# Weight rows of one load in DRAM: 4 KB apart, or 16 KB apart

## What was changed

The array of the weights in DRAM gets another order. Four consecutive units stand side by side for each partition: partition 0 of units 0, 1, 2 and 3, then partition 1 of the four, and so on. A load still takes one unit, 128 rows of 4 KB, into the same slot; its rows now begin 16 KB apart, and four units share one block of 2 MB. The host writes that order. Nothing else is different.

```diff
+ROW_UNITS = 4
...
-                sp.dma_start(raw_unit(u), stream[u]).then_inc(raw_in[raw_slot[u]], 16)
+                sp.dma_start(raw_unit(u), stream[u // ROW_UNITS, :, u % ROW_UNITS, :]).then_inc(raw_in[raw_slot[u]], 16)
...
-            sp.dma_start(raw_unit(0)[:, 0:CHUNK], stream[0, :, 0:CHUNK]).then_inc(first_half, 16)
-            sp.dma_start(raw_unit(0)[:, CHUNK:], stream[0, :, CHUNK:]).then_inc(raw_in[raw_slot[0]], 16)
+            sp.dma_start(raw_unit(0)[:, 0:CHUNK], stream[0, :, 0, 0:CHUNK]).then_inc(first_half, 16)
+            sp.dma_start(raw_unit(0)[:, CHUNK:], stream[0, :, 0, CHUNK:]).then_inc(raw_in[raw_slot[0]], 16)
...
-    stream = np.empty((UNITS, P, UNIT), np.float32)
+    stream = np.empty((UNITS // ROW_UNITS, P, ROW_UNITS, UNIT), np.float32)
     for u, blocks in enumerate(stream_plan()):
         at = 0
         for name, layer, k, col, width in blocks:
-            stream[u, :, at:at + width] = w[name][layer, k * P:(k + 1) * P, col:col + width]
+            stream[u // ROW_UNITS, :, u % ROW_UNITS, at:at + width] = w[name][layer, k * P:(k + 1) * P, col:col + width]
             at += width
```

## The computation

```python
def reference(x, ...):
    for l in range(2):
        x = x + 0.5 * swiglu(rms_norm(x, ffn1_norm[l]), ffn1_w_gate[l], ffn1_w_up[l], ffn1_w_down[l])
        h = rms_norm(x, mix_norm[l])
        if l == 0:   # differential attention (4 heads) and multi-scale pooling, one input projection
            x = x + even_mixer(h, even_w_in[0], ..., even_w_out[0], ...)
        else:        # W_out( B * conv3( C * h ) ), with B, C, h = W_in h
            x = x + odd_mixer(h, odd_w_in[0], conv_w[0], odd_w_out[0])
        x = x + 0.5 * swiglu(rms_norm(x, ffn2_norm[l]), ffn2_w_gate[l], ffn2_w_up[l], ffn2_w_down[l])
    return x

def swiglu(h, w_gate, w_up, w_down):
    return (jax.nn.silu(h @ w_gate) * (h @ w_up)) @ w_down
```

## Where the time went without the edit

| what | value |
|---|---|
| time, median of 3 runs | 794.77 us (792.85 to 816.47) |
| the profiled execution: its own time | 790.63 us |
| its span, slowest of 8 cores | 788.8 us (cores 784.4 to 788.8) |
| granted TensorE clock, the 8 cores | 0.993 to 1.000 |
| PE, DVE, ACT busy | 98%, 68%, 53% of the span |
| bytes moved by one core | 171.47 MB, mean 217 GB/s |

### One profiled run, no edit

How to read it: one execution, slowest core, us unless ns; L and a number is a source line. 1 busy time by engine, 2 the same in 40 slices (tenths; PEclk the granted TensorE clock), 3 DMA queues, 4 the chain that set the end, 5 groups by cost and what they waited for, 6 DMA issues and landing times.

```text
span 788.8 us, 9188 instructions; the slowest of 8 cores (784.4 to 788.8 us)
## 1 busy us (share of the span) xinstructions
PE 770.9 (98%) x3520; PEld 568.3 (72%) x3520; DVE 537.3 (68%) x608; ACT 419.4 (53%) x529; POOL 50.8 (6%) x52
## 2 busy tenths in 40 slices
PE   8999999999999999999999989999999999999987
PEld 7888888888888888888876556675556755547774
DVE  4565454553544636446667698898898989988877
ACT  5441231322322223225565688787787778767875
POOL 2400000000000000003250110000100000000000
PEclk9999999999999999999999999999999999999998
DMA  8993222223323233231457599999999999999995
GB/s 252 343 332 123 103 97 95 87 100 107 105 83 101 86 107 107 81 107 54 151 198 227 165 333 340 327 336 324 338 333 328 342 316 345 322 344 323 336 337 161
DMA packets 48193, 171.47 MB, mean 217 GB/s; under 512 B 5759, under 2 KB 6098, under 8 KB 48148
## 3 DMA queue, kind: packets, MB, share of 16 engines
q1 hardware_dynamic: 47860, 170.57, 64.7%
q10 hardware_dynamic: 288, 0.30, 0.3%
HBM read 170.59 MB, written 0.26 MB: 217 GB/s over the span
## 4 chain that ended last, share of the span: by engine, by line
PE 77%; DVE 10%; DMA 8%; ACT 2%; issue 1%; POOL 0%; ACTq 0%; DVEq 0%; POOLq 0%
PE ps L532 15%; PE ps L531 15%; PE ps L530 15%; PE ps L537 10%; PE ps L538 10%; PE ps L539 10%; DMA raw<-stream 7%; DVE wlo L1262 3%; DVE split_more L1262 2%; PE ps L525 1%; DMA x<-x_in 1%; DVE gx L1270 1%; ACT gx L983 1%; DVE x L1335 1%; PE ps L554 1%
## 5 line engine op out<-in xcount | busy, mean ns | idle before, releaser
L928 ACT ACTIVATE whi<-raw 128x1024 fp32r<-128x1024 f32 x173 | 179.3, 1055 | 246.8 <-PE ps L532 226.2
L1262 DVE TENSOR_TENSOR wlo<-raw,whi 128x1024 fp32r<-128x1024 f32 x173 | 210.7, 1239 | 19.5 <-ACT whi L928 19.4
L530 PE MATMUL ps<-gx,whi 128*128 128x512 f32 x348 | 135.9, 391 | 0.0
L532 PE MATMUL ps<-gx,wlo 128*128 128x512 f32 x348 | 135.4, 389 | 0.0
L531 PE MATMUL ps<-gx,whi 128*128 128x512 f32 x348 | 135.4, 389 | 0.0
L1262 DVE TENSOR_TENSOR split_more<-raw,split_more 128x1024 fp32r<-128x1024 f32 x64 | 76.2, 1216 | 0.3 <-ACT split_more L928 0.2
L531 PEld LDWEIGHTS ps<-gx,whi 128*128 128x128 f32 x348 | 65.3, 188 | 13.8 <-issue 0.2
L530 PEld LDWEIGHTS ps<-gx,whi 128*128 128x128 f32 x348 | 65.3, 188 | 13.8 <-issue 0.2
L532 PEld LDWEIGHTS ps<-gx,wlo 128*128 128x128 f32 x348 | 65.3, 188 | 13.5
L928 ACT ACTIVATE split_more<-raw 128x1024 fp32r<-128x1024 f32 x64 | 66.1, 1052 | 5.8 <-PE ps L539 3.1
L530 PE MATMUL ps<-h,whi 128*128 128x512 f32 x176 | 68.5, 389 | 0.0
(11 more groups left out here) (220 smaller groups left out, 1240.3 us busy)
## 6 DMA issues: line engine op xcount, KB each, us to landing
raw<-stream SPq DMA_DIRECT2D x241, 512.0 KB, 14.1
raw_more<-stream SPq DMA_DIRECT2D x78, 512.0 KB, 18.1
x<-x_in SPq DMA_DIRECT2D x3, 512.0 KB, 12.3
raw<-stream SPq DMA_DIRECT2D x2, 256.0 KB, 5.7
x<-x_in ACTq DMA_DIRECT2D x1, 256.0 KB, 7.0
x<-x_in SPq DMA_DIRECT2D x1, 256.0 KB, 8.1
pool_w<-w_pool SPq DMA_DIRECT2D x1, 256.0 KB
out<-x_tok SPq DMA_DIRECT2D x2, 128.0 KB, 2.3
```

The lines of the kernel that those rows point to most:

```text
L530: pe.matmul(dst, hi, moving_hi, start=begin, stop=False)
L532: return pe.matmul(dst, lo, moving_hi, start=False, stop=end)
L928: act.activation(split_unit(u)[0], raw_unit(u), ACT.Copy).then_inc(hi_done, 1)
L1262: dve.tensor_tensor(lo, raw_unit(u), hi, ALU.subtract).then_inc(lo_done, 1)
```

## Measured

The edit cost 1.0% of the run time.

The changed kernel took 803.26 us (median of 4 runs, 802.61 to 804.73) against 795.06 us before: a ratio of 1.0105, 95% interval 1.009 to 1.0119. It is slower by 1%, some 8 us, clear of noise.

A forecast was written before the change was run, and what follows sets the result against it. The prediction took weight loads from 450 us to near 781 us as the bound: 795 us before, plus 330 us times the relative change of the load rate, 3.3 us per 1%. Forecast 796 us, range 780 to 820.

The forecast's parts named there:

- a lean to slower: Whole kernel: a small lean to worse, 796 us; chance of slower by over 2% 0.22, of faster by over 2% 0.12.
- the likeliest case: Whole kernel: a change of the memory's rate within 1%, giving 796 us; chance of a time within 2% 0.66.
- only the memory's rate can move: Every weight load: bytes, transfers, order, slots and waits stay; only the memory's rate for rows 16 KB apart can change.
- From 60 to 420 us slower loads are hidden: In these 360 us DMA engines are busy 29 to 33%, TensorE idle under 1 us, so slower loads cost nothing.
- Nothing ties the rate to the rows' place: Full-queue stage at 332 GB/s: each 4 KB piece stays one run and consecutive units cover the same 2 MB.
- The sum is 330 us: From 450 us to the last load: 330 us times the relative rate change; 1% of rate is 3.3 us.
- Late loads cost as much as they are late: From 450 us on: lost load time counts directly as kernel time, 3.3 us per 1% of rate.
- The way to a clear loss: Pieces 16 KB apart, read by 16 engines in step, crowd on part of memory: 7% less rate, 309 GB/s, 820 us.

## Review

### Why the prediction was right in its bounds, and where its steps failed

The forecast was 796 us, within 780 to 820 us, most likely less than 2% of change, with a lean to slower. The kernel took 803.26 us against 795.06 us, 1.0% slower: inside the range and within 2%, but 7 us above the likeliest case. That it fell inside owes more to the width of the range than to the mechanism: the forecast reasoned with one relative change of the rate for the whole last stage, and what came was two short dips. The main cause, as the runs showed it: rows 16 KB apart whose neighbours in the same 2 MB block are the rows of the next three loads come slower when they enter a full load queue, 289 GB/s per core in place of 345 at 20 to 40 us (335 to 346 with contiguous units, by chip) and 315 in place of 333 at 460 to 500 us. With only the first 112 of the 320 units laid out that way the kernel was 1.8 us slower, with only the units from 112 on 6.2 us slower, 8.0 us together, each good to about 1 us. With the same four loads interleaved but 20 KB between the rows the loss was gone (mean span of cores 0 to 3 793.0 us, as before).

- *The bytes, the packets and the waits stay; only the memory's rate can move.* Right: 48,193 packets and 171.47 MB in both, and the main queue's packets took 70.5% of the DMA engines' span against 64.7%.
- *From 60 to 420 us slower loads are hidden.* Right. The engines were busy for 43% in place of 33% in 200 to 420 us, and TensorE stayed at 219.20 of 220 us.
- *Nothing ties the rate to the rows' place; the likeliest change is within 1%.* This is the step that failed. The rate did depend on the place, though only for a time: 16% less in the first stretch of 20 us, 5.5% less in the second of 40 us. That consecutive loads cover the same 2 MB was given as a reason for no change. It was part of the cause: with rows still 16 KB apart but consecutive loads in different blocks, the first dip was 22 GB/s and not about 56; with the four loads grouped as in the change but the pitch padded to 20 KB, there was none (343 GB/s, where before had 346, and 0.9 us over its time). The part of the 22 GB/s that belongs to the pitch is open, as consecutive loads then also began 2 MB apart.
- *The sum is 330 us (450 us to the last load) times the relative change of the rate.* Mis-shaped. While the queue stays full, the change costs nothing that could be seen after the first 40 to 80 us: against the kernel with only the early units changed the transfers were 2.8 us behind at 76 MB and 3.0 us at 170 MB. The terms measured are 1.8 us at the start, where the first matmuls wait for their data and which the sum left out; 3 us of transfer time around 450 to 490 us; and 3 us more by which the last matmuls were later than the loads.
- *Late loads cost as much as they are late.* So the forecast had it, without a term for what TensorE adds. The dip near 460 us reached TensorE only 200 us later. TensorE then waited (6.41 of 10 us busy at 700 to 710 us on the slowest core), its granted clock fell to 0.83 in that window, and on average a core spent 11.9 us at the lower level of 1.2 GHz between 660 and 780 us against 4.3 us with contiguous late units. 3 us of late data became 6 us of late matmuls; that the clock made up the difference is an estimate (half of the time at the lower level, at most 3.8 us).
- *The way to a clear loss: pieces 16 KB apart crowd on a part of the memory, 309 GB/s, 820 us.* The direction was right, and for 20 us the loss was even deeper than that (289 GB/s), but it doesn't last. Nor is a wider pitch worse: with eight units side by side, rows 32 KB apart, the kernel took 795.40 us, a ratio of 1.0002 (0.9985 to 1.0019), while with two, rows 8 KB apart, it lost 3.7 us.

The Trainium skill, "DMA: Bandwidth & Descriptors", section "Latency and other measured facts", tells that row pitches of large powers of two in HBM slow copies (its pitches are 512 KiB to 8 MiB), and that a pitch of 4 MiB padded by 4 KiB gave the full rate. The runs here agree on the padding: 16 KB padded to 20 KB gave 343 GB/s at 20 to 40 us. They show that pitches of 8 and 16 KB can cost as well, for a while, when rows of consecutive loads are interleaved. What in the memory meets there (banks, channels, the other core's reads) no run shows, and it stays open. That the loss fades because the 16 DMA engines fall out of step would fit the dip that moved with the layout (with units 0 to 23 and 108 to 143 contiguous it came at 500 to 580 us, 322 GB/s in place of 333), but it is only argued.

### What to carry to other kernels

Keep each load one contiguous block in DRAM, or pad a row pitch of 8 or 16 KB by one row; interleaving consecutive loads at such a pitch gained nothing here and cost 0.5 to 1%. A short dip of the load rate can be paid for much later, here 200 us, when TensorE gets to the units that came late, and then cost twice what the loads lost (6 us of 3). It need not: on cores whose clock was 0.97 a dip at 500 to 580 us cost 0.4 us at most, which is within the spread. To find such a loss, compare when the same byte landed and when the same matmul started in both traces; the windows in which TensorE waits are not those in which the time is lost.

### What the runs showed of the hardware that was not expected

- The same 4 KB packets took longer at a third of the load. At 200 to 420 us the mean DMA share of the 8 cores was 0.338 for 113 GB/s with contiguous units and 0.383 for 110 GB/s with rows 16 KB apart. A packet of 4 KB took 193 ns there on average with contiguous units and 227 ns with rows 16 KB apart. About half of the difference is no sign of a loss: with rows 20 and 32 KB apart, which cost no measurable time, it took 210 and 213 ns.
- The dip follows the layout and fades by itself: with units 0 to 23 and 108 to 143 contiguous it appeared at 500 to 580 us (322 GB/s in place of 333) and was gone in the window that begins at 580 us.
- With rows 8 KB apart some cores kept their full rate (347 GB/s on core 7) while others fell (299 on core 6).
- The rate of the full stage differed by 1 to 2% between executions of kernels whose times differed by less (326 to 333 GB/s), and the rate of contiguous units at 20 to 40 us by 3% between chips (335 to 346 GB/s). A difference of that size in two traces alone does not belong to the change.
- Where the dies of a chip are granted different clocks, the mean span of the cores of one die is the finer measure. On one chip that of cores 0 to 3 stayed within 792.2 to 794.1 us over ten executions of the kernel before; with rows 16 KB apart and consecutive loads in different blocks it was 794.9 us, with rows 8 KB apart 798.2 us. By the time of the slowest core the same two are 2.3 and 3.7 us slower, where the kernel before alone spreads over 2.6 us.
